# The first scale and shift of a two-block kernel: loads by row, four rows on TensorE, another order of VectorE's work

## The diff under test

The order of the first four loads becomes scale 0, shift 0, scale 1, shift 1, with `x` after the first. Each of these loads is issued as four transfers of half a MB, one for each row, with a semaphore of its own. The first half of the shift (`DIRECT`) is no longer multiplied on VectorE: TensorE takes its four rows as stationary operand against the entries of `silu(c)` (32 products) and adds them up in the bank into which the other half's sums go. VectorE's angles, its norm of `x` and `xn` now stand between the first and second half of the scale. TensorE's transposes of `xn` come ahead of the scale's sums; there are 12 products without use ahead of the shift's sums in place of 22, and 12 after them as before.

```diff
@@ -266,7 +266,7 @@
 
 SHIFT, SCALE, GATE = range(3)
 MOD_ROWS = KB // 2
-MODS_BEFORE = {0: [(0, SCALE, 0), (0, SCALE, 1), (0, SHIFT, 0), (0, SHIFT, 1)],
+MODS_BEFORE = {0: [(0, SCALE, 0), (0, SHIFT, 0), (0, SCALE, 1), (0, SHIFT, 1)],
                CHUNK_AT["ret_v", 1]: [(0, GATE, 0)], CHUNK_AT["ret_v", 2]: [(0, GATE, 1)],
                CHUNK_AT["ret_v", 3]: [(1, SCALE, 0)], CHUNK_AT["ret_g", 0]: [(1, SCALE, 1)],
                CHUNK_AT["ret_g", 1]: [(1, SHIFT, 0)], CHUNK_AT["ret_g", 2]: [(1, SHIFT, 1)],
@@ -284,6 +284,9 @@
 
 LOADS = load_plan()
 MODS = [what for kind, what in LOADS if kind == "mod"]
+BY_ROWS = 4
+DIRECT = (0, SHIFT, 0)
+SUMMED = [m for m in MODS if m != DIRECT]
 LOADED = len(LOADS)
 WEIGHTS_AT = {what: at for at, (kind, what) in enumerate(LOADS) if kind == "weights"}
 
@@ -304,7 +307,7 @@
     def total(layer, j):
         return [("mod_sum", SUMS.index((layer, j)), "D")] + ([("mod_sum_high", layer, "D")] if j == GATE else [])
 
-    g = total(0, SCALE) + [("x0T", i, "A") for i in range(4)] + total(0, SHIFT)
+    g = [("x0T", i, "A") for i in range(4)] + total(0, SCALE) + total(0, SHIFT)
     g += [("ret_q", i, "D") for i in range(RH)]
     g += [("ret_k", i, "D") for i in range(RH)]
     g += [("ret_v", i, "A") for i in range(6)] + total(0, GATE) + [("ret_v", i, "A") for i in range(6, 8)]
@@ -573,6 +576,8 @@
         rows_back = sem("rows_back")
         returned = sem("returned")
         half_filled = [sem(f"half_filled{s}") for s in range(HELD)]
+        row_filled = [[sem(f"row_filled{at}_{k}") for k in range(MOD_ROWS)] for at in range(BY_ROWS)]
+        direct_used = sem("direct_used")
         slot_filled = [sem(f"slot_filled{s}") for s in range(RING)]
         weights_used = sem("weights_used")
         mod_summed = sem("mod_summed")
@@ -722,6 +727,10 @@
             blocks = chunk_blocks(n)
             return as_rows(slot, ROWS)[:, 0:blocks, :], rows(ROW_SOURCES[name], ROWS * i, blocks)
 
+        def slot_count(at):
+
+            return 16 * sum(b >= BY_ROWS for b in range(at % RING, at + 1, RING))
+
         def unit_parts(n, half):
 
             size = ROWS * D // 2
@@ -780,9 +789,15 @@
                 if at >= RING:
                     before, m = LOADS[at - RING]
                     if before == "mod":
-                        sp.wait_ge(mod_summed, MODS.index(m) + 1)
+                        sp.wait_ge(mod_summed, SUMMED.index(m) + 1) if m != DIRECT else sp.wait_ge(direct_used, 1)
                     else:
                         sp.wait_ge(unit_ready, 2 * m + 2)
+                if at < BY_ROWS:
+                    layer, j, half = what
+                    src = rows(t["mod_w"][layer], MOD_ROWS * half, MOD_ROWS)[:, :, j * D:(j + 1) * D]
+                    for k in range(MOD_ROWS):
+                        sp.dma_start(as_rows(ring_slot(at), MOD_ROWS)[:, k, :], src[:, k, :]).then_inc(row_filled[at][k], 16)
+                    return
                 if kind == "mod":
                     layer, j, half = what
                     dst = as_rows(ring_slot(at), MOD_ROWS)
@@ -806,9 +821,8 @@
                                      u_rows[k8, :, i:i + SPAN].rearrange("(q c) x -> c q x", q=STACK)).then_inc(stacked_in[g], 16)
 
             load(0)
-            load(1)
             sp.dma_start(x[:, :, :], t["x"][0].rearrange("(t p) d -> p t d", p=P)).then_inc(x_loaded, 16)
-            for at in range(2, LOADED):
+            for at in range(1, LOADED):
                 load(at)
                 if at == WEIGHTS_AT[CHUNK_AT["conf_out", 1]]:
                     stack(1)
@@ -1022,10 +1036,11 @@
             def mod_sum(layer, j):
 
                 b = take_bank("mod_sum", SUMS.index((layer, j)))
-                if (layer, j) == (0, SHIFT):
+                direct = (layer, j, 0) == DIRECT
+                if direct:
                     pe.wait_ge(first_columns, 1)
                 else:
-                    pe.wait_ge(mod_summed, MODS.index((layer, j, 1)) + 1)
+                    pe.wait_ge(mod_summed, SUMMED.index((layer, j, 1)) + 1)
                 acc = mod_acc[layer, j]
                 if j == GATE:
                     for c in range(2):
@@ -1035,18 +1050,26 @@
                 else:
                     for m in range(KB):
                         if (layer, j) == (0, SHIFT) and m == KB // 2:
-                            pe.wait_ge(mod_summed, MODS.index((layer, j, 1)) + 1)
-                        last = mm(b[:, m:m + 1], acc[:, m * P:(m + 1) * P], ones[:, 0:1], start=True, stop=True)
+                            pe.wait_ge(mod_summed, SUMMED.index((layer, j, 1)) + 1)
+                        last = mm(b[:, m:m + 1], acc[:, m * P:(m + 1) * P], ones[:, 0:1], start=not direct, stop=not direct or m == KB - 1)
                     last.then_inc(bank_filled, 1)
 
+            pe.wait_ge(c_ready, 1)
+            b = take_bank("mod_sum", SUMS.index((0, SHIFT)))
+            at = MOD_AT[DIRECT]
+            for k in range(MOD_ROWS):
+                pe.wait_ge(row_filled[at][k], 16)
+                for m in range(KB):
+                    last = mm(b[:, m:m + 1], as_rows(ring_slot(at), MOD_ROWS)[:, k, m * P:(m + 1) * P], c_act[:, k:k + 1],
+                              start=(k == 0 and m == 0), stop=False)
+            last.then_inc(direct_used, 1)
+            pe.wait_ge(ident_loaded, 16)
+            transpose_in("x0T", xn, lambda tt: pe.wait_ge(xn_ready, tt + 1))
             pe.wait_ge(const_loaded, 16)
             mod_sum(0, SCALE)
-            pe.wait_ge(ident_loaded, 16)
-            transpose_in("x0T", xn, lambda tt: pe.wait_ge(xn_ready, tt + 1))
-            b = take_bank("mod_sum", SUMS.index((0, SHIFT)))
-            keep_busy(b[:, 0:P], 22)
+            b = take_bank("ret_q", 0)
+            keep_busy(b[:, 0:P], 12)
             mod_sum(0, SHIFT)
-            b = take_bank("ret_q", 0)
             keep_busy(b[:, 0:P], 12)
             for name in ("ret_q", "ret_k"):
                 for c in range(2):
@@ -1487,7 +1510,7 @@
                         if m == 0 and half == 0:
                             act.wait_ge(first_half, 16)
                         else:
-                            act.wait_ge(slot_filled[loaded_at(m) % RING], 16 * (loaded_at(m) // RING + 1))
+                            act.wait_ge(slot_filled[loaded_at(m) % RING], slot_count(loaded_at(m)))
                         if 2 * m + half >= UNITS:
                             act.wait_ge(*released(2 * m + half - UNITS))
                         src, dst = unit_parts(m, half)
@@ -1981,14 +2004,17 @@
                     before = SUMS[n - 1 if (layer, j) == (1, GATE) else n - 2]
                     name, i = ("mod_sum_high", before[0]) if before[1] == GATE else ("mod_sum", SUMS.index(before))
                     dve.wait_ge(bank_filled, BANK_AT[name, i] + 1)
-                dve.wait_ge(slot_filled[at % RING], 16 * (at // RING + 1))
+                if at >= BY_ROWS:
+                    dve.wait_ge(slot_filled[at % RING], slot_count(at))
                 for k in range(MOD_ROWS):
+                    if at < BY_ROWS:
+                        dve.wait_ge(row_filled[at][k], 16)
                     scale = c_act[:, MOD_ROWS * half + k:MOD_ROWS * half + k + 1]
                     if (layer, j, half, k) == (0, SHIFT, 1, MOD_ROWS - 1):
                         v.scalar_tensor_tensor(acc[:, 0:512], w[:, k, 0:512], scale, acc[:, 0:512], ALU.mult, ALU.add
                                                ).then_inc(first_columns, 1)
                         last = v.scalar_tensor_tensor(acc[:, 512:D], w[:, k, 512:D], scale, acc[:, 512:D], ALU.mult, ALU.add)
-                    elif half == 0 and k == 0:
+                    elif k == 0 and (half == 0 or (layer, j, 0) == DIRECT):
                         last = v.tensor_scalar(acc, w[:, k, :], scale, None, ALU.mult)
                     else:
                         last = v.scalar_tensor_tensor(acc, w[:, k, :], scale, acc, ALU.mult, ALU.add)
@@ -1996,7 +2022,7 @@
                         step(last)
                 last.then_inc(mod_summed, 1)
                 if half == 0:
-                    dve.wait_ge(mod_summed, MODS.index((layer, j, half)) + 1)
+                    dve.wait_ge(mod_summed, SUMMED.index((layer, j, half)) + 1)
 
             def modulations(n):
 
@@ -2063,21 +2089,20 @@
                                          ALU.mult))
                     v.tensor_tensor(xi, xi, y_tmp[:, i % 2, :], ALU.add).then_inc(emptied["D"], 1)
 
-            angles()
             dve.wait_ge(c_ready, 1)
             modulation(0, SCALE, 0)
+            angles()
             reduced_angles()
-            modulation(0, SCALE, 1)
             for tt in range(NT):
                 dve.wait_ge(sumsq_ready, tt + 1)
                 ask_root(f"rms0_{tt}", sumsq[:, tt:tt + 1], 1.0, RMS_EPS)
             shifted_angles()
             for tt in range(NT):
```

(4 more changed lines are left out.)

## What the kernel has to compute

```python
def first_block(x, c, positions, mod_w, mod_b, norm_g, ...):
    c_act = jax.nn.silu(c)
    for i in range(DEPTH):
        shift, scale, gate = jnp.split(c_act @ mod_w[i] + mod_b[i], 3, axis=-1)
        h = _rms_norm(x, norm_g[i]) * (1.0 + scale[:, None, :]) + shift[:, None, :]
        ...
        x = x + gate[:, None, :] * y
    return _rms_norm(x, final_g)
```

## The kernel as it stood

| what | value |
|---|---|
| median of three runs | 1698.17 us (1697.3 to 1698.59) |
| profiled execution, its own time | 1696.72 us |
| profiled execution, span | 1694.8 us |
| TensorE (PE) busy | 1586.5 us, 94% |
| VectorE (DVE) busy | 619.6 us, 37% |
| ScalarE (ACT) busy | 401.1 us, 24% |
| DMA, mean over the span | 312 GB/s |
| DMA, first fortieth of the span (42 us) | 364 GB/s |

### One profiled run, no edit

One profiled execution on the slowest core, in us unless ns is written; L12 is line 12 of the kernel. 1 busy time (PEld: TensorE's weight loads), 2 busy tenths in 40 slices (PEclk: granted clock), 3 DMA queues, 4 the chain that ended last, 5 costly groups with the idle time before them and its releaser, 6 DMA issues.

```text
span 1694.8 us, 28697 instructions
## 1 busy us (share of the span) xinstructions
PE 1586.5 (94%) x12712; PEld 1000.4 (59%) x12712; DVE 619.6 (37%) x891; ACT 401.1 (24%) x544; POOL 42.4 (3%) x49
## 2 busy tenths in 40 slices
PE   4999999998999999999999999999899998899985
PEld 4988678877969998899535432353223532235321
DVE  7887656766786555475500000000000000000013
ACT  2334445454334334332111010101001000001010
POOL 0000002000000000000100000000000000000000
PEclk9999999999999999999999999999999999999998
DMA  9789244813656756466899999999999999999994
GB/s 364 241 328 361 91 174 161 295 53 116 203 146 229 261 205 242 149 224 260 313 413 386 400 410 422 409 419 421 410 421 413 417 421 413 421 421 420 420 421 199
DMA packets 121073, 529.33 MB, mean 312 GB/s; under 512 B 10544, under 2 KB 18496, under 8 KB 77664
## 3 DMA queue, kind: packets, MB, share of 16 engines
q1 hardware_dynamic: 111984, 511.39, 76.5%
q10 hardware_dynamic: 6976, 9.10, 1.6%
q0 software_dynamic: 1984, 6.96, 1.2%
HBM read 521.02 MB, written 15.30 MB: 316 GB/s over the span
## 4 chain that ended last, share of the span: by engine, by line
PE 56%; SPq 9%; DMA 8%; DVE 4%; issue 1%; ACT 1%; POOL 0%; DVEq 0%; ACTq 0%
PE psum L1338 25%; SPq L839 9%; PE psum L895 7%; PE psum L897 7%; PE psum L896 7%; PE psum L1345 6%; DMA ring<-in_experts 5%; DMA spare<-in_experts 3%; PE psum L1357 2%; DVE R L2299 1%; DVE units L1899 1%; PE psum L1186 1%; PE psum L1233 0%; DVE R L2286 0%; PE psum L1204 0%
## 5 line engine op out<-in xcount | busy, mean ns | idle before, releaser
L1899 DVE TENSOR_TENSOR units<-ring,units 128x2048 fp32r<-128x2048 f32 (+1 forms) x115 | 254.9, 2251 | 126.1 <-ACT units L1496 125.3
L2599 DVE TENSOR_TENSOR R<-R,psum 128x256 f32<-128x256 f32 (+1 forms) x76 | 30.4, 400 | 710.1 <-ACT R L1788 710.1
L1496 ACT CAST units<-ring 128x2048 fp32r<-128x2048 f32 (+1 forms) x115 | 211.0, 1879 | 208.3 <-PE psum L897 174.1
L895 PE MATMUL psum<-xr,units 128*128 128x256 f32 x864 | 245.7, 284 | 5.2 <-DVE xr L2388 2.4
L896 PE MATMUL psum<-xr,units 128*128 128x256 f32 x864 | 244.7, 283 | 0.0
L897 PE MATMUL psum<-xr,units 128*128 128x256 f32 x864 | 244.7, 283 | 0.0
L895 PEld LDWEIGHTS psum<-xr,units 128*128 128x128 f32 x864 | 165.9, 192 | 6.6 <-issue 3.7
L896 PEld LDWEIGHTS psum<-xr,units 128*128 128x128 f32 x864 | 165.9, 192 | 0.3 <-issue 0.2
L897 PEld LDWEIGHTS psum<-xr,units 128*128 128x128 f32 x864 | 165.9, 192 | 0.0
L1338 PE MATMUL psum<-spare,X 128*32 128x512 f32 (+1 forms) x1632 | 155.6, 531 | 2.0 <-issue 1.2
L1338 PE MATMUL psum<-ring,X 128*32 128x512 f32 (+1 forms) x1440 | 144.7, 551 | 0.7 <-issue 0.6
(11 more groups left out here) (317 smaller groups left out, 1642.1 us busy)
## 6 DMA issues: line engine op xcount, KB each, us to landing
spare<-in_experts SPq DMA_DIRECT2D x176, 1024.0 KB, 27.0
ring<-in_experts SPq DMA_DIRECT2D x160, 1024.0 KB, 26.9
ring<-in_mod_w SPq DMA_DIRECT2D x12, 2048.0 KB, 9.6
ring<-in_ret_w_in SPq DMA_DIRECT2D x11, 2048.0 KB, 9.9
ring<-in_fox_w_in SPq DMA_DIRECT2D x8, 2048.0 KB, 8.3
ring<-in_sc_w_in SPq DMA_DIRECT2D x6, 2048.0 KB, 8.7
ring<-in_ffn_w_gate SPq DMA_DIRECT2D x5, 2048.0 KB, 7.9
ring<-in_ffn_w_up SPq DMA_DIRECT2D x5, 2048.0 KB, 7.6
```

The source lines that it names most:

```text
L895: mm(dst, left[0], right[0], start=first, stop=False)
L1496: nc.scalar.copy(dst[0], src).then_inc(unit_high, 3 - len(parts))
L1899: return v.tensor_tensor(dst, src, high.bitcast(F32), ALU.subtract)
L2599: v.tensor_tensor(to, left, right, ALU.mult).then_inc(turn_emptied, 1)
```

## Measured

About level: a run takes 0.32% more time than it did.

The changed kernel took 1704.84 us, the median of seven runs (1699.52 to 1707.17), the kernel before 1698.59 us in seven runs beside it: a ratio of 1.0032 with a 95% interval of 1.0021 to 1.0043. In a later set of runs on another occasion it was 1.0021 (1.0011 to 1.0031; 1703.36 against 1699.54 us). It is slower, by 0.2 to 0.3%. The profiled execution took 1707.17 us with a span of 1705.4 us, the longest of its set, so its span overstates the loss.

A forecast was written before the change was run, and what follows sets the result against it. VectorE and ScalarE were taken to set the pace together in the first 36 us, with DMA full; starting the first products 1.1 us earlier gave 1698.2 - 1.1 = 1697.1 us, range 1694.3 to 1700.0.

The forecast's parts named there:

- follow the shift's sums near 32 us: Start of the kernel: TensorE's last fillers, which ended at 39.65 us, come after these sums and leave some 5 us idle.
- The landing of the weights: Start of the kernel: the first retention weights land at 32.4 us as before, and their cast ends at 34.32 us.
- Nothing is taken from the DMA queue: Start: the same 8 MB of modulation weights and 1 MB of x stand ahead of the first retention weights.
- The slow rate: TensorE's first products after the idle gap: sums took 3.55 us after an idle start, 1.95 later; 1 to 3 us lost.
- a shift of the start is carried to the end: Behind the first products: TensorE is nearly always busy, so the 1.1 us gained at the start should carry through.
- The saving on VectorE: Start: four rows fewer, about 4 x 1.3 us; beyond about 1.1 us it turns into a wait for DMA.

## Afterwards

### Why the prediction was wrong

The main cause: 32 products of one column (the direct products, which take four weight rows over from VectorE) were put on TensorE ahead of all its other early work, and by the trace they took 13.8 us, from 15.7 to 29.5 us, where the prediction gave them no time. The first retention product, for which the whole kernel waits, was to start 1.1 us earlier by the prediction; it started 5.6 us late in both traces, and the time rose by a ratio of 1.0032 and, in a second set of runs, 1.0021. With a delay of 5.1 us alone, made in the kernel before by more fillers (products without use), it rose by 1.0028 (1.0018 to 1.0038). So the rows explain the late start, and a late start of this size costs about what the change cost. Not every shift of the start shows in the time, though (see the last point).

- **The step that failed: the sum left out TensorE's new work.** The prediction took VectorE as what sets the start, relieved it of four rows, and wrote that TensorE's last fillers "follow the shift's sums near 32 us". Those sums, which add up the shift vector and must be through before the first product, ran from 41.4 to 43.2 us. Each of the 32 products is two records, each with a load of 128 columns of weights, and the rows of the kernel before had the price: 16 sum records of the same shape took 3.55 us at one place and 1.95 us at another, which makes 7.8 to 14.2 us for 64; 13.8 us were measured. As TensorE works in order, transposes (3.65 us), the scale's sums (3.4 us) and 12 fillers (5.45 us) came on top before the shift's sums could start. With the four rows back on VectorE the first product started at 41.7 us in place of 46.15 us; with only the 12 fillers between the sums left out it started at 42.9 us and the time was 1.0003 of before (0.9994 to 1.0013). A product with one column isn't cheap for being narrow: in the same stretch a record with one moving column took 0.215 us and one of the fillers, with 128, 0.227 us, both with the same load of weights. The Trainium skill, "TensorE: Matmul & The Clock Gate", section "LDWEIGHTS (loading the stationary operand)", says that the time of a weight load goes by its columns; the pair of records fits that, but no run here changes the columns of these loads.
- **The landing of the weights.** The prediction had the first retention weights land at 32.4 us as before. Its reason, "Nothing is taken from the DMA queue", was right in bytes and wrong in time: the weights' slot is the one the direct rows lie in, so their load waited for TensorE until 29.55 us, where it had waited for VectorE until 22.6 us; the queue ran dry, at 33 GB/s between 29.5 and 31 us, and the weights landed 2.6 us late. Alone that didn't set the start, since the sums came later still; once the 12 fillers were left out, it did.
- **The slow rate.** The prediction saw it as a risk behind 32 us, after an idle gap of 5 us. In the changed kernel there was no such gap, and the slow rate ruled from the first direct product to 41 us: 0.21 to 0.23 us for a record on TensorE's chain, where sums and fillers took 0.12 us each behind 41 us. With 30 fillers put ahead of the direct products, the granted clock read 1.00 for the first 12 records (0.10 us each) and 0.50 for the rest (0.21 us). The Trainium skill, the same page, section "What's actually happening", names two states, 1.2 and 2.4 GHz, the lower by default; the trace agrees in those two levels. Where an experiment made a gap, the risk came true: with the four rows back on VectorE TensorE waited 6.9 us for it, the granted clock fell to 0.50 in that wait, and sums and fillers behind it took 7.7 us in place of some 4.8 us (estimated from the fast rows), which alone can account for the 1.2 us by which that kernel started late.
- **What held.** VectorE was through its rows at 31.3 us, with 31.5 us forecast. That a shift of the start is carried to the end held for the delay of 5.1 us, at 3.1 to 6.5 us. The saving on VectorE became a wait of 4.0 us, for TensorE and not for DMA. Loads by row cost nothing that shows: a kernel with them, with the direct rows on VectorE and those 12 fillers moved into an idle stretch, took 1.0001 of before (0.9990 to 1.0012).
- **What is open.** The times don't follow the start in every kernel. With the direct rows on VectorE and the fillers left where they are, the start was only 1.2 us late, yet the ratio was 1.0022 (1.0012 to 1.0031), no better than the change; with the 12 fillers left out it was 2.4 us late at a ratio of 1.0003. The traces don't tell why. Executions of one kernel lay up to 9.6 us apart, in the traces by stretches at a lower granted clock and stalls between 200 and 500 us, of which a second trace of the kernel before showed some as well (3.3 us longer than its first).

### What to carry to other kernels

Before work is moved from a busy engine to an idle one, price it on the receiving engine from a row of the same shape, and list what stands behind it in that engine's order and which buffer it releases; an idle engine still has a queue that others wait for. TensorE was a bad place for products with one moving column here: each of their records has a full load of weights and took 0.215 us, where one with 128 columns took 0.227 us. A start late by 5.1 us cost 3.1 to 6.5 us at the end of this kernel, but smaller shifts of the start did not show in the time one to one.

### What the runs showed of the hardware that was not expected

The granted clock fell while TensorE was busy. With 30 fillers first and a pause of 1.4 us behind them, it fell at 17 us, 1.3 us into the direct products, and read 0.50 to 40 us, through one-column products, transposes, sums and twelve more fillers, and 1.00 again in 41 to 44 us.

The column can mislead at the start of a trace. In the changed kernel the same products ran at 0.215 us with a granted clock of 1.00 in every window of the first 60 us, and with 30 fillers first the column read 1.00 from the start too, though 6 or 7 of the fillers' weight loads fall in each microsecond from 5 to 10 us and 10 or 11 from 10 to 14 us. There the pace of a known row tells more than the column.
